# Four cores of a sequence own 11, 9, 7 and 5 blocks in place of 8 each

## The diff under test

The four cores of a sequence own 11, 9, 7 and 5 blocks. The number of prefix blocks is what lies ahead, rounded up to an even number and at least 2, so the four programs have (prefix, owned) = (2, 11), (12, 9), (20, 7) and (28, 5) blocks. The body of the builder becomes a function `role(npre, nown)`, called four times, and all four programs stand in one binary; each core picks one by two nested branches on its number modulo 4, with a barrier of all engines at each entry and end. As the number of blocks is now odd, the last pair of a program is half empty: its k, v and q are still projected for the whole pair in stage 1, its output gate only for the tiles that exist; in stage 2 k and q for the whole pair, v for the tiles that exist. To make room in SBUF, `tri_f` moves from the root into stage 1, with a load of its own, and the scratch tile `ojk` goes, its junk output being written to `cat` behind one more wait. Input and output tensors get the size of the largest program. Below is the diff without the lines that only move to the right.

```diff
-def build_program(npre, nown):
-    NS = npre + nown
-    NTOK = NS * SBT
+OWN = (11, 9, 7, 5)
+ROLES = tuple((max(2, -(-sum(OWN[:j]) // 2) * 2), OWN[j]) for j in range(4))
+
+
+def build_program():
+    NALL = max(-(-(a + b) // 2) for a, b in ROLES) * 512
...
-    xs = dr("xs", [NTOK, D])
-    xsT = dr("xsT", [D, NTOK])
+    xs = dr("xs", [NALL, D])
+    xsT = dr("xsT", [D, NALL])
...
-    out_d = dr("out", [nown * SBT, D], kind="ExternalOutput")
+    out_d = dr("out", [max(OWN) * SBT, D], kind="ExternalOutput")
...
+        def role(npre, nown):
+            made.append((npre, nown))
+            NTOK = (npre + nown) * SBT
...
-            NSB = NTOK // 512
+                NSB = -(-NTOK // 512)
...
+                tri_f = SB(s1, "tri_f", [128, 128])
...
+                            e.dma_start(out=tri_f[:], in_=cst[:, 2, :]).then_inc(s_ml, 16)
...
-                    it = [("f", QORD[3 * j_ + i]) for i in range(3)] + [("g", j_)]
+                        it = [("f", QORD[3 * j_ + i]) for i in range(3)] + [("g", j_)] * (t_ < T)
...
-            NA = NTOK // 512 - npre // 2 + 1
-            NT = 4 * (NA - 1)
+                NA = -(-NTOK // 512) - npre // 2 + 1
+                NT = nown * TT
...
-            ojk = SB(s1, "ojk", [128, 512], BF16)
...
-                it += [("v", j, p) for p in range(4)]
+                    it += [("v", j, p) for p in range(min(4, NT - 4 * (j - 1)))]
...
-                        e.activation(out=ojk[:], in_=oatt[:], func=AF.Square, accum_out=oss[:]).then_inc(s_on, 1)
+                                e.wait_ge(s_pt, i)
+                            e.activation(out=cat[:], in_=oatt[:], func=AF.Square, accum_out=oss[:]).then_inc(s_on, 1)
...
+        who = nc.partition_id() % 4
+        with nc.If(who < 2):
+            nc.all_engine_barrier()
+            with nc.If(who == 0):
+                nc.all_engine_barrier()
+                role(*ROLES[0])
+            with nc.Else():
+                nc.all_engine_barrier()
+                role(*ROLES[1])
+            nc.all_engine_barrier()
+        with nc.Else():
+            nc.all_engine_barrier()
+            with nc.If(who == 2):
+                nc.all_engine_barrier()
+                role(*ROLES[2])
+            with nc.Else():
+                nc.all_engine_barrier()
+                role(*ROLES[3])
+            nc.all_engine_barrier()
...
+        pre, own = ROLES[j]
+        end = sum(OWN[:j + 1]) * SBT
+        lead = (pre + own) * SBT - end
+        xsn = np.zeros((max(-(-(p + o) // 2) for p, o in ROLES) * 512, D), np.float32)
+        xsn[lead:lead + end, :] = x[b, :end, :]
```

More of the change, by code:

```diff
@@ L431, in chain @@
                         if n:
                             e.wait_ge(s_S, n)
-                            e.wait_ge(s_Sb, n)
-                        for h in range(4):
-                            e.matmul(b5[:, h * 128:(h + 1) * 128], lhsT=Yt[n % 2][:, h, :], rhs=Vb[n % 3][:, h, :], start=True, stop=False)
-                            m = e.matmul(b5[:, h * 128:(h + 1) * 128], lhsT=nWT[:, h, :], rhs=Sbf[:, h, :], start=False, stop=True)
-                        m.then_inc(s_pV, 1)
-                    elif st == 3:
-                        e.wait_ge(s_Vn, n + 1)
-                        heads(b5, lambda h: Kd[n % 3][:, h, :], lambda h: Vn[:, h, :]).then_inc(s_pS, 1)
-                        if own(n):
-                            b7_free(("pq", n))
-                            heads(b7, lambda h: cqT[s % 3][:, h, tsl], lambda h: Sbf[:, h, :]).then_inc(s_pq, 1)
-                    elif st == 6 and own(n):
-                        b7_free(("po", n))
-                        heads(b7, lambda h: PTd[n % 3][:, h, :], lambda h: Vn[:, h, :]).then_inc(s_po, 1)
@@ L642, in chain, with out_scale @@
+                        e.tensor_tensor(out=Scl[:], in0=Sst[:], in1=col4(sc[s % 2][:, 3, 4 * t:4 * t + 4]), op=ALU.mult).then_inc(s_Sc, 1)
+                    def out_scale(o):
+                        e.wait_ge(s_on, o + 1)
                         if o:
                             e.wait_ge(s_cat, o)
-                        for h in range(4):
-                            m = e.activation(out=O1[:, h, :], in_=Odn[:, h, :], func=AF.Square, accum_out=oss[:, h:h + 1])
-                        m.then_inc(s_on, 1)
@@ new lines, in square @@
+                    def square(q):
+                        kind, s, p, a0, a1 = ITEMS[q]
+                        if kind != "f" or 4 <= p < 8:
+                            return
+                        src = ckT[s % 3][:, p, :] if p < 4 else cqT[s % 3][:, p - 8, :]
+                        e.wait_ge(s_si, NSI[q])
+                        if s:
+                            e.wait_ge(s_pco, s)
+                        e.tensor_tensor(out=sqk[:, p if p < 4 else p - 4, :], in0=src, in1=src, op=ALU.mult).then_inc(s_sq, 1)
@@ new lines, in halo @@
+                    def halo(q):
+                        kind, s, p, a0, a1 = ITEMS[q]
+                        e.wait_ge(s_pc, NCV[q])
+                        e.tensor_copy(out=prw[:, p, 0:3], in_=prw[:, p, 512:515]).then_inc(s_hl, 1)
+                    for tau in SLOTS:
+                        for st in range(8):
+                            a = 8 * tau + st
+                            if 0 <= tau - 5 < T:
+                                pre(tau - 5, st)
+                            if st == 0 and tau % 4 == 0 and 0 <= tau // 4 - 1 < NSB:
+                                softplus_b(tau // 4 - 1)
+                            if st == 1 and TPRE <= tau - 8 < T:
+                                out_scale(tau - 8 - TPRE)
+                            if st == 5 and tau % 4 == 0 and 0 <= tau // 4 - 1 < NSB:
+                                parts(tau // 4 - 1)
+                            if st == 6 and 0 <= tau - 6 < T:
+                                scale_state(tau - 6)
+                            if st == 7 and tau % 4 == 1 and 0 <= tau // 4 + 1 < NSB:
+                                x_scale(tau // 4 + 1)
+                            if a in CONV:
+                                halo(CONV[a])
+                            if a in SILU:
+                                square(SILU[a])
@@ new lines, in sp_deep, with load_tok, load_part @@
+                def sp_deep(e):
+                    UP = ((2, 3), (2, 6), (3, 1), (3, 5))
+                    def load_tok(i):
+                        e.dma_start(out=xtok[:], in_=xs[i * 128:(i + 1) * 128, :]).then_inc(s_xt, 16)
+                    def load_part(v):
+                        s, i = v // 4, v % 4
+                        e.dma_start(out=xTq[v % 2][:], in_=xsT[256 * i:256 * (i + 1), s * 512:(s + 1) * 512].rearrange("(a p) n -> p a n", p=128)).then_inc(s_xq[v % 2], 16)
+                    load_tok(0)
+                    load_part(0)
+                    load_part(1)
+                    for tau in SLOTS:
+                        for st in range(8):
+                            i = tau + 6
+                            if st == 5 and 0 <= i < 4 * NSB - 1:
+                                e.wait_ge(s_sx, i + 1)
+                                load_tok(i + 1)
+                            if 0 <= tau // 4 + 1 < NSB and (tau % 4, st) in UP:
+                                v = 4 * (tau // 4 + 1) + UP.index((tau % 4, st))
+                                if v + 2 < 4 * NSB:
+                                    e.wait_ge(s_u, v + 1)
+                                    load_part(v + 2)
@@ new lines, in role @@
+                with nc.Block() as block:
+                    block.tensor(pe_deep)
+                    block.scalar(act_deep)
+                    block.vector(dve_deep)
+                    block.gpsimd(pool_deep)
+                    block.sync(sp_deep)
+            s13 = ExitStack()
+            W1a = SB(s13, "W1a", [128, 8, 3072], BF16)
+            WA = SB(s13, "WA", [128, 12288], BF16)
+            uA = SB(s13, "uA", [128, 8, 512], BF16)
+            WinA = WA[:].rearrange("p (k n) -> p k n", k=8)
@@ new lines, in role, with conv_step @@
+                            B7["rb", j] = len(B7)
+                    if a - 1 in AT and ITEMS[AT[a - 1]][0] != "v":
+                        B7["nr", AT[a - 1]] = len(B7)
+                    if (a - 8) % 5 == 0 and 0 <= (a - 8) // 5 < NT:
+                        B7["tr", (a - 8) // 5] = len(B7)
+                NW = 63
+                AEND = max(STEP) + 2
+                def conv_step(w):
+                    if w < 12:
+                        return (-54, -46, -42)[w // 4] + w % 4
+                    if w < 23:
+                        return -30 + w - 12
+                    if w < 47:
+                        return -10 + (w - 23) * (AEND + 8) // 24
+                    return AEND + 1 + w - 47
@@ new lines, in role, with converted, pe_att, b7_free @@
+                CONVERT = {}
+                for w in range(NW):
+                    CONVERT.setdefault(conv_step(w), []).append(w)
+                MIX = ((512, 0), (1024, 1), (0, 2))
```

(239 more changed lines are left out.)

2497 lines of the change are left out of this document (1096 added, 1401 removed).

## The computation

```python
u = rms_norm(h, mix_norm_gain)
proj = u @ w_in                                    # 1024 -> 3592
aq, ak, av, dqkv, dgate, da, db = split(proj)
o_att = rms_norm(chunked_rel_attention(aq, ak, av, ...), att_out_gain)   # own chunk + 8 past
dqkv = causal_short_conv(dqkv, dn_conv_w)          # 4 taps, SiLU
dq, dk, dv = split(dqkv)
o_dn = gated_delta_rule(dq, dk, dv, log_decay, beta)   # state S per head, 128x128, chunk by chunk
o_dn = rms_norm(o_dn, dn_out_gain) * silu(dgate)
h = h + concatenate([o_att, o_dn]) @ w_out
z = rms_norm(h, ffn_norm_gain) @ w_ff1             # 1024 -> 4096
h = h + square(relu(z)) @ w_ff2
```

```python
v_new = val - kc @ S
o = qd @ S + att @ v_new
S = S * cd + kt @ v_new
```

## The kernel as it stood

| what | value |
|---|---|
| time, median of 3 | 2369.22 us (2368.81 to 2380.04) |
| span of the profiled execution, slowest core | 2364.4 us |
| spans of the 8 cores | 2342.5 to 2364.4 us |
| busy, PE / ACT / DVE / POOL | 75% / 45% / 36% / 36% |
| last output of the recurrence into `catdn` | starts at 1306.4 us |
| first row of the feed-forward stage in the chain of waits | 1802.92 us |
| HBM read, written | 168.91 MB, 16.78 MB |

### One profiled run, no edit

The page is one execution under the profiler, slowest core; times in us unless marked ns, Lnnn a source line. Parts: engine busy times, 40 slices in busy tenths (PEclk is TensorE's granted clock), DMA queues, the critical chain, the costliest instruction groups (busy, mean ns, idle before and its releaser), DMA issues. The chain is left out here.

```text
span 2364.4 us, 53430 instructions; the slowest of 8 cores (2342.5 to 2364.4 us)
## 1 busy us (share of the span) xinstructions
PE 1770.1 (75%) x18806; PEld 1035.9 (44%) x19070; DVE 856.2 (36%) x1634; ACT 1055.3 (45%) x2149; POOL 844.8 (36%) x1186
## 2 busy tenths in 40 slices
PE   0488888888888888988876035777875589988898
PEld 0144444444444544544555012333333446666664
DVE  1245555555555555555545222233322200000000
ACT  2256656555566656665655123644532222222220
POOL 7134443344444434443432243232361323333330
PEclk9989898888899989999965568899987889999999
DMA  6422212222122122100000653344253510111111
GB/s 203 126 90 65 64 46 73 64 64 73 55 64 71 48 64 64 55 28 19 2 2 2 196 177 117 115 144 134 94 188 143 176 60 21 43 54 46 54 37 54
DMA packets 62514, 189.15 MB, mean 80 GB/s; under 512 B 5680, under 2 KB 5808, under 8 KB 61104
## 3 DMA queue, kind: packets, MB, share of 16 engines
q1 hardware_dynamic: 62256, 185.71, 23.9%
HBM read 168.91 MB, written 16.78 MB: 79 GB/s over the span
## 5 line engine op out<-in xcount | busy, mean ns | idle before, releaser
L553 PE MATMUL ps<-uT,WinD 128*128 128x512 bf16 x1024 | 330.6, 417 | 43.2 <-DVE uT L783 14.6
L1658 POOL TENSOR_TENSOR aT<-rz 128x256 bf16<-128x256 f32 x256 | 158.1, 622 | 360.1 <-ACT rz L1613 358.6
L726 DVE TENSOR_TENSOR XY<-ps,XY 128x256 bf16<-128x256 f32 x320 | 134.7, 421 | 332.9 <-PE ps L403 332.5
L1557 PE MATMUL ps<-nT,W1a 128*128 128x256 bf16 x1536 | 187.1, 288 | 51.4 <-ACT rz L1613 40.2
L599 ACT ACTIVATE ABt<-ps 128x512 bf16<-128x512 f32 (+1 forms) x320 | 177.1, 553 | 105.5 <-PE ps L387 88.0
L1557 PEld LDWEIGHTS ps<-nT,W1a 128*128 128x128 bf16 x1536 | 157.8, 103 | 80.1 <-issue 54.6
L960 POOL COPY prw<-prw 128x3 bf16<-128x3 bf16 x144 | 38.4, 267 | 395.9 <-PE ps L563 395.5
L1646 DVE TENSOR_TENSOR hr<-ps,hr 128x512 f32<-128x512 f32 x32 | 22.1, 692 | 430.1 <-PE ps L1570 430.1
L688 ACT ACTIVATE prw<-ps 128x512 bf16<-128x512 f32 x144 | 86.4, 600 | 196.3 <-PE ps L553 196.2
L563 PE MATMUL ps<-prw,dgw 128*128 128x512 bf16 x574 | 160.3, 404 | 5.5 <-ACT prw L688 1.8
L1613 ACT ACTIVATE rz<-ps 128x256 f32<-128x256 f32 x256 | 97.2, 382 | 135.1 <-PE ps L1557 120.4
(11 more groups left out here) (264 smaller groups left out, 4158.5 us busy)
## 6 DMA issues: line engine op xcount, KB each, us to landing
xtok<-xs SPq DMA_DIRECT2D x64, 512.0 KB, 3.4
xTq<-xsT SPq DMA_DIRECT2D x64, 512.0 KB, 4.2
stgA<-w_ff SPq DMA_DIRECT2D x40, 512.0 KB, 4.5
fstg<-w_ff SPq DMA_DIRECT2D x24, 512.0 KB, 4.7
xtokA<-xs SPq DMA_DIRECT2D x20, 512.0 KB, 4.6
xTqA<-xsT SPq DMA_DIRECT2D x20, 512.0 KB, 4.3
stgD<-w_in SPq DMA_DIRECT2D x8, 1028.0 KB, 5.9
xres<-xs SPq DMA_DIRECT2D x16, 512.0 KB, 5.0
```

Source lines behind the costliest of these rows:

```text
L553: m = e.matmul(bank[:, 0:512], lhsT=Wc(kt, c0, c0 + 128), rhs=U[:, kt, :], start=(kt == 0), stop=(kt == 7))
L726: e.tensor_tensor(out=flat(X[:]), in0=ps[4][:, 0:256], in1=flat(X[:]), op=ALU.add).then_inc(s_XY, 1)
L1557: m = e.matmul(ps[z % 4][:, 0:SBT], lhsT=W1c(kt, ft), rhs=nT[ob % 2][:, kt, :], start=(kt == 0), stop=(kt == 7))
L1658: e.tensor_tensor(out=aT[ob % 2][:, ft, :], in0=rz[z % 2][:], in1=rz[z % 2][:], op=ALU.mult).then_inc(s_aT, 1)
```

## Measured

Change in run time: -9.5%.

The changed kernel takes 0.9047 times the time of before, 95% interval 0.9015 to 0.9079. The profiled execution took 2145.93 us with a span of 2144.6 us, against a median of 2369.26 us before.

What follows compares the result with a forecast made beforehand. The slowest core bounds the kernel, here the first two programs at 2130 and 2126 us; with 20 us for the half pair, 5 for branches and 5 above the span about 2158, taken as 2150 us, range 2112 to 2192.

Steps and rivals of the forecast that it cites:

- the first two programs set the end: Whole kernel: programs of 2+11 and 12+9 blocks end last, at 2130 and 2126 us; the other two about 2080 and 2035.
- 30 us of extras: Added to the spans: 20 us for half-empty pairs, perhaps 5 for branches and fetch, some 5 from span to reported time.
- The prefix block at 31.1 us: Recurrence stage only: 12 pairs took 746.3 us, so each prefix block dropped or added counts 31.1 us.
- The owned block at 150.5 us: Three stages: 43.7 us in the recurrence, 41.6 in attention, 65.2 in the feed-forward part, together 150.5 us a block.
- The odd block at an estimated 20 us: Odd totals: the last half pair is projected for nothing in two stages, 20 us together, half of each pair's work partly hidden.
- Branches and instruction fetch at 5 us: Program entry: nested branches, their barriers and a fresh start of instruction fetch cost perhaps 5 us.
- The reported time 5 us above the span: End of the kernel: the reported time lies some 5 us above the span.
- The rival, a lower clock with the cores in different stages and code fetched late all along: Whole program: lower TensorE clock and late fetch of fourfold code eat the 220 us gain, about 2390 us; slower 0.03.
- The worry that the additional owned blocks might be priced too high: Recurrence: the last owned pair looks dearer than the one before, so three more may cost less; 2158 became 2150 us.

## Afterwards

### Why the prediction was right, and which of its terms were off

**The main cause.** The kernel ends when its slowest core does, and before the change every core had 24 prefix and 8 owned blocks. An owned block costs 151.6 us (measured by adding two to a core with 12 prefix blocks), a prefix block 33.3 us (measured by taking 22 away). The core at the end of the sequence therefore gets shorter by giving owned blocks away even though it receives prefix blocks for them, and the cores in front have room for them because they need few prefix blocks. Both halves are needed: with the zeros in front dropped and 8 owned blocks left on every core, the first core was done at 1633.6 us and the kernel still took 1.0016 times its time of before. The other half alone was not run; by the prices an estimated 2363 + 3 x 151.6 = 2818 us, since a core with 11 owned blocks behind 24 others would be longer than any was before. With 11, 9, 7 and 5 owned blocks the slowest core, with 12 + 9, takes 2144.6 us, and the kernel 0.9047 times its time of before.

**That the first two programs set the end, at 2130 and 2126 us before extras:** right for the second of them. The first (2 + 11 blocks) ended at 2121.9 us on one die and 2130.4 us on the other, 23 and 14 us ahead of the second, where the forecast had it 4 us behind. The forecast then added its 30 us of extras to about 2128, between the two; on the slower one they give 2160.

**The prefix block at 31.1 us:** this term was mis-sized. It was half the mean time of twelve pairs, and two of those intervals (31.4 and 38.1 us) were the filling of the pipeline; the other ten pairs took 67.7 us each, and the cores that ran 22 blocks fewer were 33.3 us a block shorter. On the program that lost 22 prefix blocks this makes 48 us that the forecast did not see, on the one that lost 12 it makes 26 us.

**The owned block at 150.5 us:** right, 151.6 us measured, or 149.7 without the later start of the longer programs. Its stage 1 part, 43.7 us, was read from one pair that took 87.4 us, where three full pairs of the 2 + 11 program took about 92 (46 us a block). Two more owned blocks made stage 1 longer by 97.3 us on one core and 79.2 us on the core in the same place of the other die, a mean of 44.1 us a block. That spread hides a difference of this size.

**The odd block at an estimated 20 us:** mis-sized too, it costs about 37 us (33.6 and 40.8). The forecast called the empty half partly hidden and charged 20 us for it, of the 85 us that half a pair costs by its own prices for the two stages; more than half of it was hidden, but less than that charge needs. The ninth owned block of a core with 12 prefix blocks cost 63.3 us in stage 1 and 61.2 us in stage 2, and the tenth 34.0 and 19.6 us.

**Branches and instruction fetch at 5 us:** about right on the program that ends last. Without any branch, the same 12 + 9 program began its first row scale 7.8 and 5.5 us earlier on the two cores; it ended 7.7 and 10.5 us earlier in the executions with a trace, and 4 us earlier on the mean of all, where cores with that same program differ by 15 us and more. The first load of the body went out 3 us later in the 2 + 11 program (6.8 to 9.8 us) and 11.4 us later in the 28 + 5 one (7.4 to 18.8 us). How much of this is the fetch of instructions was not separated.

**The reported time 5 us above the span:** too much. In the three executions of the changed kernel that the ratio rests on it lay 1.3, 2.2 and 2.5 us above the slowest core.

**The rival, a lower clock with the cores in different stages and code fetched late all along:** it did not happen. With all cores in step on 12 + 9 blocks the slowest took 2147.2 us, in the mix 2144.6 us, at clocks of 0.891 to 0.896 and of 0.894 and 0.896. In the last stage, a block took 65.0 and 65.1 us in the changed kernel and 65.2 before.

**Why 2150 us nevertheless fits.** The mechanism was right, the closeness of the number in part luck. On the 12 + 9 program the terms that were off nearly cancel: -26 for the prefix, +17 for the odd block, +1 for the owned one, +1 for the branches, -4 from the span to the reported time, together -11 us on the 2156 us that the forecast's terms give for this program. With the measured prices, 2349.1 - 12 x 33.3 + 151.6 + 37 + 6 = 2144 us, as measured; the 6 is the later first row scale (75.9 to 81.7 us). This is no independent check to the microsecond: the 37 us were measured on this same program, and the core that starts the sum took from 2344.2 to 2364.1 us in 13 other executions of the kernel before. The same sum, with the later start of each program, gives 2127 us for 2 + 11 (measured 2121.9), 2114 us for 20 + 7 (2107.0) and 2087 us for 28 + 5 (2073.7). The last is 13 us too long. The difference arises in stage 1, which by the measured shares should have become 22 us longer (133 for four prefix blocks, -132 for three owned ones, 22 for the odd one), and was 2 us shorter; 10 us of that are spread, since the same stage with 24 + 8 blocks took that core 1234.0 us before and 1223.8 us with 8 owned blocks on every core of the changed kernel. The cause of the rest is open. The worry that the additional owned blocks might be priced too high did not come true (151.6 against 150.5 us), so taking 8 us off for it was luck.

### What to carry to other kernels

Where cores carry a recurrence each for itself, price both kinds of work on the core that ends last, and share the outputs so that the sums agree, not the counts; leaving work out on cores that are early gains nothing by itself. Read a stage's unit price from intervals in the middle of it and not from its mean, since the filling makes the mean too small (31.1 against 33.8 us here), and multiply only that. Where work goes by pairs, an odd share pays a good part of the missing half: here about 37 us of the 85 that the half costs, measured at 9 owned blocks and repeated at 11. All four shares of this split are odd.

### What the runs showed of the hardware

Four programs in one binary, chosen by nested branches, cost a core little: the last program began its body 11.4 us later than the single program did, and the rest ran at the old pace (65.0 and 65.1 us a block in stage 3). The delay grows with the way through the branches: the first load of the body came 3.0 us later in the program that stands under no `Else`, 6.9 and 7.0 us in the two under one `Else`, 11.4 us in the one under two, and 3.2, 6.6, 6.7 and 11.4 us on the other die. What in the branches takes this time was not separated. Cores in four different stages at once neither helped nor disturbed each other within the 15.5 us that the eight cores in step with the same program differ by anyway: the same 12 + 9 program took 2144.6 us in the changed kernel, 2143.1 us beside 8, 10 and 11 owned blocks, and 2136.9 us in step without branches.
